# A streaming encoder step on one core: the normed row tile is no longer stored and reloaded, 117 expert rows move from VectorE to TensorE, and the order tables are changed

## The chip, the cores and the metric

The kernel runs on one core of a Trainium2 chip. The metric is the device time of one execution in microseconds (us); less is better. TensorE (PE) multiplies matrices, VectorE (DVE), ScalarE (ACT) and GpSimd (POOL) work on rows, SyncE (SP) only issues transfers. All five run their own instruction list in order and wait for one another through semaphores. All transfers share 16 DMA engines.

## The reference, cut to what matters

One layer for 1024 new frames (8 tiles of 128 rows, numbered 0 to 7) and 32 frames of a running stream (tile 8). What the change touches is the last part, a product-key expert layer. For every row 8 heads pick 16 experts each out of 16384, so 128 experts per row, and each expert is one row of u and one of v:

```python
x  = x + (sigmoid(gA) * a + sigmoid(gB) * b) @ w_o        # a: gated conv, b: differential attention
xn = rmsnorm(x, norm2_g)
# peer_ffn(xn): experts e (n, 128) and gates g (n, 128) from two top-16 searches per head
ue = jnp.take(u, e, axis=0)
h  = jax.nn.gelu(jnp.einsum('nkd,nd->nk', ue, xn))
ve = jnp.take(v, e, axis=0)
x  = x + jnp.einsum('nk,nkd->nd', g * h, ve)              # everything is fp32, d = 1024
```

## The kernel before

The 9 tiles go in three passes (tiles 0 to 2, 3 to 5, 6 to 8). A pass is first attention (`attend`, with its projections and the conv branch) and then the merge (`middle`): conv blocks, gates, output projections, `w_o`, the norm, and the query projection whose scores `find_tops` searches on VectorE. `routing` combines them into expert numbers, in units of 2 or 4 heads.

The expert layer is cut into **slots**. Slot q = 128 t + k is expert k of all 128 rows of tile t; there are 1056 of them (tile 8 takes 32, since its 32 rows are spread over four groups of partitions). For each slot GpSimd issues one indirect gather (`gather`, L737) that brings 128 rows of u and v, 8 KB each, into one of `RING` = 9 buffers. VectorE multiplies the u half with the normed rows and sums (`dot`, L1783), ScalarE applies gelu and the gate (`slot`, L1321 and L1325). Then the v half is added to the tile's sum in one of two ways, which `by_dve(q)` decides from the table `SHARED` (first slot, end, share, of how many):

- on TensorE: ScalarE makes a 64-wide diagonal of the weights (L1332), and TensorE multiplies it with the v half in four 64x64x512 matmuls that accumulate in two PSUM banks (`weigh`, L1077);
- on VectorE: one multiply-add over 128x1024 into `xa` (`add_row`, L1795), two slots later.

`SHARED` never takes the first 14 and the last 4 slots of a tile for VectorE (the first 4 in tile 0). The buffer is free for the gather of slot q + 9 when the v half is used. At the end of a tile TensorE adds `xa` into PSUM (`add_start`, L1091), and ScalarE copies the sum out and stores it.

`xa` begins a tile as the residual row x (DRAM `x1`), and `xb` holds the normed row (DRAM `xs`). In the merge of a pass VectorE adds the residual (`add_rows`), ScalarE squares, GpSimd takes the power -0.5 into `rx`, VectorE norms in place (`norm_rows`, L1747), and SP stores x to `x1` and the normed rows to `xs` at block 45 of the merge. ScalarE's queue loads the next tile's `xs` rows into the other half of `xb` at slot 64 of a tile (`load_row`), and `x1` into `xa` at slot 6, after the sum of the tile before has left it.

Passes 1 and 2 run between the slots. Each engine walks through the slot numbers from -340 on and puts in, ahead of the work of slot q, every step whose own position is not above q. The positions are written out by hand: `ATT` gives start and slots per step of the attention of a pass, `PLAN` gives where the merge starts and how many TensorE columns of it go to one slot, `UNIT_AT` gives start and spacing of each routing unit. So these numbers set the order of instructions on all engines; nothing is decided at run time.

Of the kernel before, what the change touches and what calls it, by code (L numbers as in the profile page):

```python
# [279 lines left out]
def build_tail(nc, A, keep):  # L280

    with ExitStack() as ctx:
# [363 lines left out]
        def _(pool):  # L646
# [105 lines left out]
        def _(pe):  # L752
# [175 lines left out]
            def middle(rb):  # L928
# [75 lines left out]
                def turn_rows(i):  # L1004

                    m = rows_of(tiles[i])
                    for h in range(2):
# [107 lines left out]
        def _(act):  # L1115
# [113 lines left out]
            def middle(rb):  # L1229
# [27 lines left out]
                def square_rows(i):  # L1257
# [691 lines left out]
```

## Time and profile before

| | before |
|---|---|
| median of 3 runs | 3828.57 us (3826.69 to 3834.05) |
| the profiled execution | 3828.75 us, span 3826.9 us |
| VectorE busy | 2519.1 us (66%) |
| TensorE busy | 3148.4 us (82%), mean granted clock 0.88 |
| ScalarE busy | 1457.2 us (38%) |
| GpSimd busy | 1497.4 us (39%) |
| moved by DMA | 1338.62 MB, mean 350 GB/s |
| slots | first dot at 594 us, last at 3814 us |

Busy shares are means over stages with different limits. The first 594 us are the first pass, without slots; from there to the end the slots run, and in most of it passes 1 and 2 beside them. What a change is worth has to be read in the stretch where it acts.

### The profile page before, as it was taken

The numbers are of one execution on the slowest core, as the hardware profiler recorded it, in microseconds if no ns is written. First come the engines' busy times: TensorE is split into PE (matmuls) and PEld (weight loads), VectorE is DVE, ScalarE is ACT, GpSimd is POOL, SyncE is SP. The second block draws the span as 40 slices with busy tenths as digits, with TensorE's granted clock in tenths as the row PEclk, the third lists the DMA queues.
The fourth block names the chain that finished last, engine by engine and source line by source line (L and its number), as shares of the span: only waits on it lengthen the run. The fifth ranks groups of instructions, "written<-read, shape, count | busy, mean of one in ns | idle before, by whom it ended". The sixth has DMA issues, their size and how long they took to land.

```text
span 3826.9 us, 46601 instructions
## 1 busy us (share of the span) xinstructions
PE 3148.4 (82%) x14585; PEld 1448.0 (38%) x14585; DVE 2519.1 (66%) x5860; ACT 1457.2 (38%) x4439; POOL 1497.4 (39%) x1411
## 2 busy tenths in 40 slices
PE   7999998788988999796888887778888866666666
PEld 4555555344434554352334342445424411111111
DVE  4332018888888864678777777886566965656664
ACT  3222002356662243323456555224433333333333
POOL 2110003355654432424545464443343343344442
PEclk9999999899988999897889898889998966666666
DMA  5223338799999999989999999999999999999998
GB/s 184 92 84 112 99 132 325 276 387 389 417 391 404 418 417 380 413 334 368 413 341 401 353 375 382 374 417 416 418 416 419 396 404 419 420 420 419 411 420 339
DMA packets 252390, 1338.62 MB, mean 350 GB/s; under 512 B 27280, under 2 KB 65968, under 8 KB 116720
## 3 DMA queue, kind: packets, MB, share of 16 engines
q0 software_dynamic: 152400, 1108.54, 71.1%
q1 hardware_dynamic: 94032, 214.18, 15.3%
q10 hardware_dynamic: 5712, 12.91, 0.9%
q8 instruction: 118, 1.93, 0.2%
q14 instruction: 128, 1.05, 0.1%
HBM read 1309.44 MB, written 26.10 MB: 349 GB/s over the span
## 4 chain that ended last, share of the span: by engine, by line
PE 46%; DMA 22%; DVE 16%; ACT 7%; issue 4%; DVEq 2%; ACTq 1%; POOL 1%; POOLq 0%
DMA mix<-in_peer_uv,tl_idx 11%; DMA ringx<-in_peer_uv,tl_idx 10%; PE tl_ps L1077 9%; PE tl_ps L983 9%; PE tl_ps L816 7%; PE tl_ps L1060 4%; PE tl_ps L964 3%; PE tl_ps L996 3%; PE tl_ps L881 3%; DVE ringx L1783 3%; DVE mix L1783 3%; PE tl_ps L791 2%; DVE xa L1795 2%; PE tl_ps L850 2%; DMA mix<-in_peer_uv,tl_itop 1%
## 5 line engine op out<-in xcount | busy, mean ns | idle before, releaser
L737 POOL DMA_INDIRECT ringx<-in_peer_uv,tl_idx x568 | 675.0, 1188 | 878.5 <-PE tl_ps L1077 589.6
L1077 PE MATMUL tl_ps<-ringx,tl_dg 64*64 64x512 f32 x3808 | 650.8, 770 | 292.2 <-ACT tl_dg L1332 287.4
L1783 DVE CUSTOM_DVE_ANT_0 ringx<-ringx,xb 128x1024 f32<-128x1024 f32 x585 | 708.6, 1221 | 277.2 <-DMA ringx<-in_peer_uv,tl_idx 246.1
L737 POOL DMA_INDIRECT mix<-in_peer_uv,tl_idx x456 | 543.3, 1191 | 827.1 <-PE tl_ps L1077 484.0
L1321 ACT ACTIVATE tl_hg<-tl_hd 128x1 f32<-128x1 f32 x1056 | 213.3, 202 | 1417.6 <-DVE tl_hd L1783 1406.1
L1783 DVE CUSTOM_DVE_ANT_0 mix<-mix,xb 128x1024 f32<-128x1024 f32 x471 | 571.1, 1222 | 244.5 <-DMA mix<-in_peer_uv,tl_idx 218.5
L1077 PE MATMUL tl_ps<-mix,tl_dg 64*64 64x512 f32 x2832 | 471.9, 749 | 231.7 <-ACT tl_dg L1332 227.4
L983 PE MATMUL tl_ps<-tl_xr,low 128*128 128x384 f32 (+1 forms) x1280 | 399.0, 466 | 8.3 <-DVE tl_xr L1709 8.3
L1077 PEld LDWEIGHTS tl_ps<-ringx,tl_dg 64*64 64x64 f32 x3808 | 120.4, 155 | 671.9 <-ACT tl_dg L1332 573.7
L1325 ACT ACTIVATE tl_hw<-tl_hg,tl_gw 128x1 f32<-128x1 f32 x1024 | 301.5, 294 | 74.8 <-issue 5.7
L983 PEld LDWEIGHTS tl_ps<-tl_xr,low 128*128 128x128 f32 x1280 | 242.7, 194 | 182.2 <-issue 53.1
L1332 ACT ACTIVATE tl_dg<-tl_eye,tl_hw 128x64 f32<-128x64 f32 x830 | 288.6, 348 | 59.3 <-issue 1.8
L816 PE MATMUL tl_ps<-low,tl_xr 128*128 128x384 f32 (+1 forms) x768 | 291.8, 527 | 2.7 <-ACT u L1191 2.4
L1077 PEld LDWEIGHTS tl_ps<-mix,tl_dg 64*64 64x64 f32 x2832 | 86.9, 152 | 515.1 <-ACT tl_dg L1332 450.0
L1060 PE MATMUL tl_ps<-tl_xr,low 128*128 128x384 f32 (+2 forms) x768 | 252.9, 467 | 1.5 <-ACTq L1275 1.5
L964 PE MATMUL tl_ps<-tl_xr,low 128*128 128x384 f32 (+1 forms) x768 | 236.4, 467 | 0.6 <-ACT tl_xr L1170 0.6
L816 PEld LDWEIGHTS tl_ps<-low,tl_xr 128*128 128x128 f32 (+1 forms) x768 | 134.5, 185 | 175.1 <-issue 98.9
L964 PEld LDWEIGHTS tl_ps<-tl_xr,low 128*128 128x128 f32 x768 | 150.4, 199 | 98.8 <-issue 30.4
L1060 PEld LDWEIGHTS tl_ps<-tl_xr,low 128*128 128x128 f32 x768 | 137.6, 192 | 130.0 <-issue 77.1
L1559 DVE TENSOR_REDUCE tl_nb<-tl_ps 128x1 f32<-128x128 f32 (+5 forms) x144 | 110.7, 805 | 101.0 <-PE tl_ps L795 58.5
L1716 DVE TENSOR_TENSOR u<-tl_ps,u 128x384 f32<-128x384 f32 (+1 forms) x48 | 25.1, 522 | 207.2 <-PE tl_ps L983 202.8
L1795 DVE SCALAR_TENSOR_TENSOR xa<-mix,tl_hw,xa 128x1024 f32<-128x1024 f32 x117 | 149.8, 1280 | 5.6 <-issue 4.9
(221 smaller groups left out, 3888.7 us busy)
## 6 DMA issues: line engine op xcount, KB each, us to landing
low<-in_wall SPq DMA_DIRECT2D x240, 512.0 KB, 7.8
low<-in_watt SPq DMA_DIRECT2D x60, 512.0 KB, 9.1
ringx<-in_peer_uv,tl_idx POOLq DMA_INDIRECT x568, 14.3
mix<-in_peer_uv,tl_idx POOLq DMA_INDIRECT x456, 13.7
ringx<-in_watt SPq DMA_DIRECT2D x12, 512.0 KB, 6.4
u<-in_x_prompt SPq DMA_DIRECT2D x8, 512.0 KB, 12.2
out_y_prompt<-xa ACTq DMA_DIRECT2D x16, 256.0 KB, 8.6
tl_xr<-in_ck_t SPq DMA_DIRECT2D x8, 512.0 KB, 7.9
```

Of the source, the lines that this page charges most:

```text
L737: nc.gpsimd.indirect_dma_start(out=ring[q % RING].rearrange("p a d -> p (a d)"), out_offset=None, in_=A["peer_uv"], in_offset=bass.Indirec ...
L816: last = nc.tensor.matmul(o, xn[:, c, i * P:i * P + n], w[:, :, c, :], start=(c == 0), stop=(c == DC - 1))
L881: last = nc.tensor.matmul(ps[:, (3, 5, 3)[k], 0:nr], w[:, c, :], xn[:, c, 0:nr], start=(c == 0), stop=(c == DC - 1))
L964: last = nc.tensor.matmul(ps[:, 2 + 3 * (cc % 2) + k, 0:n], w[:, c, :], xnr[:, c, 0:n], start=(c == 0), stop=(c == DC - 1))
L983: last = nc.tensor.matmul(ps[:, 2 + k, 0:n], w[:, c, :], src[k][:, c, 0:n], start=(c == 0), stop=(c == DC - 1))
L1060: last = nc.tensor.matmul(ps[:, 2 + qb % 2, cols], w[:, c, :], xT[:, c, cols], start=(c == 0), stop=(c == DC - 1))
L1077: last = nc.tensor.matmul(ps[half_of(h), b, :], dg[rows, npe(q) % DIAGS, :], ring[q % RING][rows, 1, h * 512:(h + 1) * 512], start=k == 0, ...
L1321: nc.scalar.activation(hg[:, j:j + 1], hd[:, j:j + 1], ACT.Gelu)
L1325: gate = nc.scalar.activation(hw[:, j:j + 1], hg[:, j:j + 1], ACT.Copy, scale=table(gw, tops, t)[:, k:k + 1])
L1332: nc.scalar.activation(dg[:, npe(q) % DIAGS, :], eye[:], ACT.Copy, scale=hw[:, j:j + 1]).then_inc(s["dg_done"], 1)
L1783: nc.vector.tensor_tensor_reduce(out=ring[q % RING][:, 0, :], in0=ring[q % RING][:, 0, :], in1=xb[:, t % 2, :], scale=1.0, scalar=0.0, op0 ...
L1795: nc.vector.scalar_tensor_tensor(out=xa[:], in0=ring[q % RING][:, 1, :], scalar=hw[:, k % TOPK:k % TOPK + 1], in1=xa[:], op0=ALU.mult, op1 ...
```

## The change

Four things change. (1) The normed rows are no longer stored and loaded, except those of tile 8. `xa` becomes two halves; at slot 64 of a tile ScalarE's queue loads the next tile's x into the other half, `rx` keeps a column per tile, and VectorE norms the tile into `xb` ahead of the tile's first dot. Tile 8's normed rows go into the place of the gain, `g2b`. The waits on `xs_out` go. (2) `SHARED` gives VectorE no slot in 0 to 170 and in 518 to 680; by the table VectorE adds 226 rows before and 109 after. (3) The third merge gets 1203 columns per slot for 1100 and the third attention 0.944 slots per step for 0.93; the second merge starts at 175.3 for 176.5. (4) Several routing units start or step differently.

```diff
-ATT = ((-330, 1.0), (29.5, 0.75), (366, 0.93))
+ATT = ((-330, 1.0), (29.5, 0.75), (366, 0.944))
-PLAN = ((-106.5, 1600, 1600, 7), (176.5, 1, 1750, 7), (549, 1, 1100, 7))
+PLAN = ((-106.5, 1600, 965, 7), (175.3, 1, 1750, 7), (549, 1, 1203, 7.0))
-SHARED = ((0,170,1,6),(170,300,3,4),(336,520,1,6),(520,680,2,3))
+SHARED = ((0, 170, 0, 6), (171, 299, 3, 4), (336, 519, 1, 6), (518, 680, 0, 3))
-UNIT_AT = ((-3.1, 0.2), (11.1, 1), (19.9, 1), (28.5, 1), (40, 3), (68, 3), (130, 4), (170, 5), (325, 3), (350, 3),
-           (394, 4), (450, 5), (514, 5), (560, 5), (742, 3), (774, 4), (850, 4), (900, 4), (950, 4), (985, 4))
+UNIT_AT = ((-3.1, 0.1), (11.1, 0.5), (19.9, 1), (28.5, 1), (40, 3), (68, 3), (130, 4), (170, 5), (325, 3.4), (350, 3), (394, 4.8), (450, 3.6), (511.7, 5), (560, 5), (742, 2.6), (775.6, 4), (850, 4), (900, 4), (951.4, 4), (984.0, 4))
...
-        rx = sb("rx", [P, 3])
+        rx = sb("rx", [P, NT + 1])
...
-                        for i, t in stored:
-                            sp.wait_ge(s["xn_done"], 3 * rb + i + 1)
-                            sp.dma_start(rows_in(A["xs"], t), X[:rows_of(t), i, :]).then_inc(s["xs_out"], 16)
+                        if rb + 1 == PASSES:
+                            sp.wait_ge(s["xn_done"], 3 * PASSES)
+                            sp.dma_start(rows_in(A["xs"], NT), X[:DEC, 2, :]).then_inc(s["xs_out"], 16)
...
-            def load_x1(t):
+            def load_row(t):
 
                 act.wait_ge(s["x1_out"], 48 * (t // 3 + 1))
-                act.dma_start(xa[:rows_of(t)], rows_in(A["x1"], t)).then_inc(s["xa_in"], 16)
-
-            def load_row(t):
-
-                act.wait_ge(s["xs_out"], 48 * (t // 3 + 1))
-                if t < NT:
-                    act.dma_start(xb[:, t % 2, :], rows_in(A["xs"], t)).then_inc(s["xb_in"], 16)
-                else:
+                if t > 1:
+                    act.wait_ge(s["y_out"], 32 * (t - 1))
+                act.dma_start(xa[:rows_of(t), t % 2, :], rows_in(A["x1"], t)).then_inc(s["xa_in"], 16)
+                if t == NT:
+                    act.wait_ge(s["xs_out"], 16)
                     for q in range(4):
-                        act.dma_start(xb[q * DEC:(q + 1) * DEC, t % 2, :], rows_in(A["xs"], t)).then_inc(s["xb_in"], 16)
+                        act.dma_start(g2b[q * DEC:(q + 1) * DEC, :], rows_in(A["xs"], t)).then_inc(s["xb_in"], 16)
...
-                if k == 6 and t:
-                    act.wait_ge(s["y_out"], 32 * t)
-                    load_x1(t)
...
                 if k == 0 and t:
-                    dve.wait_ge(s["xb_in"], 16 * t if t < NT else 16 * (NT + 3))
+                    dve.wait_ge(s["xa_in"], 16 * t)
+                if k == 0 and t == NT:
+                    dve.wait_ge(s["xb_in"], 64)
+                elif k == 0 and t:
+                    dve.drain()
+                    nc.vector.scalar_tensor_tensor(out=xb[:], in0=xa[:, t % 2, :], scalar=rx[:, t:t + 1], in1=g2b[:],
+                                                   op0=ALU.mult, op1=ALU.mult)
+                    dve.drain()
                 dve.wait_ge(landed[q % RING], 16 * (q // RING + 1))
```

In the order, the third merge on TensorE shows it best. Before, around slots 601 to 610 (L1077 are the matmuls of an expert row, L983 those of the merge):

```order
L1077 MATMUL tl_ps<-ringx,tl_dg 64x512 x4
L983 MATMUL tl_ps<-tl_xr,low 128x288 x11
L1077 MATMUL tl_ps<-mix,tl_dg 64x512 x4
L983 MATMUL tl_ps<-tl_xr,low 128x288 x12
L1077 MATMUL tl_ps<-ringx,tl_dg 64x512 x4
L983 MATMUL tl_ps<-tl_xr,low 128x288 x11
```

After, around slots 600 to 604 (L1074 are the expert row's, L980 the merge's):

```order
L1074 MATMUL tl_ps<-ringx,tl_dg 64x512 x4
L980 MATMUL tl_ps<-tl_xr,low 128x288 x4
L1074 MATMUL tl_ps<-ringx,tl_dg 64x512 x4
L980 MATMUL tl_ps<-tl_xr,low 128x288 x4
L1074 MATMUL tl_ps<-ringx,tl_dg 64x512 x4
L980 MATMUL tl_ps<-tl_xr,low 128x288 x4
L1074 MATMUL tl_ps<-mix,tl_dg 64x512 x4
L980 MATMUL tl_ps<-tl_xr,low 128x288 x4
L1074 MATMUL tl_ps<-mix,tl_dg 64x512 x4
L980 MATMUL tl_ps<-tl_xr,low 128x288 x5
```

Before, one slot in three stood on TensorE with 11 or 12 merge matmuls behind it; after, each slot does, with 4 or 5 behind it.

VectorE in the same pass, before, at slots 535 to 539, the end of the third attention (L1783 is a dot with its read-out, L1795 an added row):

```order
L1783 ISA ringx,tl_hd<-ringx,xb 128x1024
L1783 ISA tl_hd 128x1
L1795 SCALAR_TENSOR_TENSOR xa<-mix,tl_hw,xa 128x1024
L1783 ISA ringx,tl_hd<-ringx,xb 128x1024
L1783 ISA tl_hd 128x1
L1795 SCALAR_TENSOR_TENSOR xa<-mix,tl_hw,xa 128x1024
L1783 ISA ringx,tl_hd<-ringx,xb 128x1024
L1783 ISA tl_hd 128x1
L1559 TENSOR_REDUCE tl_nb<-tl_ps 32x1
```

And after, at slots 511 and 512, the change of tile (L1780 is the dot, L1776 the new norm):

```order
L1780 ISA ringx,tl_hd<-ringx,xb 128x1024
L1780 ISA tl_hd 128x1
L1612 TENSOR_SCALAR u<-u,tl_ro 32x128
L1776 SCALAR_TENSOR_TENSOR xb<-xa,tl_rx,tl_g2b 128x1024
L1780 ISA ringx,tl_hd<-ringx,xb 128x1024
L1780 ISA tl_hd 128x1
```

The added rows between the dots of the first excerpt are gone after the change, and one norm stands ahead of the first dot of each of the tiles 1 to 7.

## Rows read from the trace of the kernel before

**Rows 1.** The page's 40 equal slices of the span: DMA share and rate.

```profile
DMA  5223338799999999989999999999999999999998
GB/s 184 92 84 112 99 132 325 276 387 389 417 391 404 418 417 380 413 334 368 413 341 401 353 375 382 374 417 416 418 416 419 396 404 419 420 420 419 411 420 339
```

**Rows 2.** Stretches: us, busy us (instructions) per engine, granted clock, DMA share, GB/s.

```profile
core 0: us, PE busy (x) PEld busy (x) DVE busy (x) ACT busy (x) POOL busy (x), PEclk, DMA share, GB/s
594.00:937.00 343.00, 285.52 (x1482) 141.29 (x1481) 297.26 (x926) 156.11 (x462) 155.65 (x140) 0.94 0.88 352
937.00:1160.00 223.00, 197.21 (x1169) 94.79 (x1168) 179.84 (x382) 147.86 (x432) 135.34 (x131) 0.94 1.00 404
2292.00:2348.00 56.00, 44.63 (x260) 17.90 (x262) 37.64 (x91) 35.44 (x94) 26.53 (x27) 0.91 0.95 365
2348.00:2425.00 77.00, 43.46 (x196) 20.71 (x192) 66.95 (x109) 33.94 (x97) 39.56 (x30) 0.67 0.89 353
2425.00:2826.00 401.00, 329.66 (x1380) 192.88 (x1373) 290.21 (x501) 138.00 (x372) 158.70 (x128) 0.91 1.02 417
2898.00:2997.00 99.00, 97.54 (x563) 53.19 (x563) 77.12 (x316) 36.95 (x141) 39.82 (x35) 1.00 1.01 418
2997.00:3080.00 83.00, 64.68 (x393) 29.00 (x395) 76.18 (x272) 34.00 (x119) 36.03 (x32) 0.89 0.97 374
3080.00:3734.00 654.00, 417.69 (x2076) 74.06 (x2071) 389.60 (x796) 232.17 (x785) 267.86 (x260) 0.68 1.01 418
```

**Rows 3.** Dots (L1783, two instructions per slot) in three of these stretches.

```profile
594.00:937.00 343.00, 116.98 (x193) 0.94 0.88 352
...
2425.00:2826.00 401.00, 157.63 (x257) 0.91 1.02 417
...
3080.00:3734.00 654.00, 313.67 (x513) 0.68 1.01 418
```

**Rows 4.** Rows added by VectorE (L1795) in the stretches that lose them.

```profile
594.00:937.00 343.00, 19.22 (x15) 0.94 0.88 352
937.00:1160.00 223.00, 11.50 (x9) 0.94 1.00 404
...
2348.00:2425.00 77.00, 20.05 (x16) 0.67 0.89 353
2425.00:2826.00 401.00, 93.88 (x74) 0.91 1.02 417
```

**Rows 5.** DMA issues: out<-in, queue, count, KB each, us to landing.

```profile
x_rows<-u SPq DMA_DIRECT2D x7, 512.0 KB, 8.2
xs_rows<-u SPq DMA_DIRECT2D x7, 512.0 KB, 7.6
xb<-xs_rows ACTq DMA_DIRECT2D x7, 512.0 KB, 8.3
```

**Rows 6.** Groups by line: VectorE's added rows; and the norm, single instructions.

```profile
L1795 DVE SCALAR_TENSOR_TENSOR xa<-mix,tl_hw,xa 128x1024 f32<-128x1024 f32 x117 | 149.8, 1280 | 5.6 <-issue 4.9 <-ACT tl_hw L1325 0.4
...
L1747 DVE SCALAR_TENSOR_TENSOR xb<-xa,tl_rx,tl_g2b x1: 1283/1283/1283, 551.1 to 551.1; 128x1024 f32<-128x1024 f32 x1
```

**Rows 7.** TensorE in order of time, third merge: start us, us, instruction (two records per matmul).

```profile
2600.59 5.60 PE L983 MATMUL tl_ps<-tl_xr,low 128*128 128x288 f32 x22
2606.12 1.09 PE L1077 MATMUL tl_ps<-ringx,tl_dg 64*64 64x512 f32 x8
2607.14 2.21 PE L983 MATMUL tl_ps<-tl_xr,low 128*128 128x288 f32 x8
```

**Rows 8.** Waits from 2425 to 2826 us: total us, times, longest.

```profile
POOL ringx L737 <- DVE xa L1795: 92.9, 32, 6.6
POOL mix L737 <- DVE xa L1795: 82.6, 34, 10.2
...
PE tl_ps L1077 <- ACT tl_dg L1332: 51.7, 22, 4.8
```

More of the change, by code:

```diff
@@ L1010, in turn_rows @@
                             pe.wait_ge(s["xn_done"], 3 * rb + i + 1)
-                        rows = X[:m, i, :] if rb or i else xb[:, 0, :]
+                        rows = X[:m, i, :] if rb or i else xb[:]
                         for c in range(4 * h, 4 * h + 4):
@@ L1090, in add_start @@
                     rows = half_of(b)
-                    last = nc.tensor.matmul(ps[half_of(h), b, :], ident[rows, rows], xa[rows, h * 512:(h + 1) * 512],
+                    last = nc.tensor.matmul(ps[half_of(h), b, :], ident[rows, rows], xa[rows, t % 2, h * 512:(h + 1) * 512],
                                             start=False, stop=True, skip_group_check=True)
@@ L1109, in _ @@
                 for h in range(2):
-                    last = nc.tensor.matmul(ps[:DEC, 2 + h, :], sel[half_of(h), :], xb[half_of(h), 1, b * 512:(b + 1) * 512],
+                    last = nc.tensor.matmul(ps[:DEC, 2 + h, :], sel[half_of(h), :], xa[half_of(h), 1, b * 512:(b + 1) * 512],
                                             start=b == 0, stop=b == 1)
@@ L1262, in square_rows @@
                     act.wait_ge(s["x_done"], 3 * rb + i + 1)
-                    rows = X[:m, i, :] if rb or i else xa[:]
+                    rows = X[:m, i, :] if rb or i else xa[:, 0, :]
                     nc.scalar.activation(ps[:m, 2 + 2 * i:4 + 2 * i, :].rearrange("p a b -> p (a b)"), rows, ACT.Square,
@@ L1727, in add_rows @@
                         dve.wait_ge(s["w0_done"], 1)
-                    out = X[:m, i, :] if rb or i else xa[:]
+                    out = X[:m, i, :] if rb or i else xa[:, 0, :]
                     nc.vector.tensor_tensor(out, ps[:m, 2 + 2 * i:4 + 2 * i, :].rearrange("p a b -> p (a b)"), X[:m, i, :],
@@ L1735, in add_eps @@
                     dve.wait_ge(s["sq_done"], 3 * rb + i + 1)
-                    nc.vector.tensor_scalar(rx[:m, i:i + 1], ssx[:m, i:i + 1], EPS, None, ALU.add).then_inc(s["se_done"], 1)
+                    nc.vector.tensor_scalar(rx[:m, tiles[i]:tiles[i] + 1], ssx[:m, i:i + 1], EPS, None, ALU.add).then_inc(s["se_done"], 1)
                 def norm_rows(i):
@@ L1745, in norm_rows @@
                         dve.wait_ge(s["x1_out"], 48 * rb + 48)
-                    src, out = (X[:m, i, :], X[:m, i, :]) if rb or i else (xa[:], xb[:, 0, :])
-                    nc.vector.scalar_tensor_tensor(out=out, in0=src, scalar=rx[:m, i:i + 1], in1=g2b[:m],
+                    src, out = (X[:m, i, :], X[:m, i, :]) if rb or i else (xa[:, 0, :], xb[:])
+                    nc.vector.scalar_tensor_tensor(out=out, in0=src, scalar=rx[:m, tiles[i]:tiles[i] + 1], in1=g2b[:m],
                                                    op0=ALU.mult, op1=ALU.mult).then_inc(s["xn_done"], 1)
@@ L1780, in dot @@
                 if k == 0 and t:
-                    dve.wait_ge(s["xb_in"], 16 * t if t < NT else 16 * (NT + 3))
+                    dve.wait_ge(s["xa_in"], 16 * t)
[6 more added lines that the diff above has]
+                    dve.drain()
                 dve.wait_ge(landed[q % RING], 16 * (q // RING + 1))
-                nc.vector.tensor_tensor_reduce(out=ring[q % RING][:, 0, :], in0=ring[q % RING][:, 0, :], in1=xb[:, t % 2, :],
+                nc.vector.tensor_tensor_reduce(out=ring[q % RING][:, 0, :], in0=ring[q % RING][:, 0, :], in1=xb[:] if t < NT else g2b[:],
                                                scale=1.0, scalar=0.0, op0=ALU.mult, op1=ALU.add,
@@ L1790, in add_row @@
                 dve.wait_ge(s["hw_done"], ndve(q) + 1)
-                if t:
-                    dve.wait_ge(s["xa_in"], 16 * t)
                 if ndve(q):
                     dve.wait_ge(s["used_dve"], ndve(q))
-                nc.vector.scalar_tensor_tensor(out=xa[:], in0=ring[q % RING][:, 1, :], scalar=hw[:, k % TOPK:k % TOPK + 1],
-                                               in1=xa[:], op0=ALU.mult, op1=ALU.add).then_inc(s["used_dve"], 1)
+                nc.vector.scalar_tensor_tensor(out=xa[:, t % 2, :], in0=ring[q % RING][:, 1, :], scalar=hw[:, k % TOPK:k % TOPK + 1],
+                                               in1=xa[:, t % 2, :], op0=ALU.mult, op1=ALU.add).then_inc(s["used_dve"], 1)
             def tables():
@@ L1842, in _ @@
             dve.wait_ge(s["used_pe"], npe(LAST))
-            nc.vector.tensor_copy(xb[:, 1, :], acc[:, :])
+            dve.wait_ge(s["y_out"], 32 * NT)
+            nc.vector.tensor_copy(xa[:, 1, :], acc[:, :])
             nc.vector.drain().then_inc(s["acc_done"], 1)
```

21 lines of the change are left out of this document (9 added, 12 removed).

## The prediction

> **What bounds the kernel now.** Read first the two lines by slices [rows 1]. Until slice 6 DMA is a third busy; that is the first pass, which the change leaves almost alone. From then on the rate stands near 418 GB/s in most slices, and the gaps below it are where another engine holds the slots up. The same by stretches [rows 2]: from 3080 to 3734 us, where slots run alone, DMA has a share of 1.01 at 418 GB/s while TensorE is busy for 418 of 654 us and VectorE for 390. There 256.5 slots (513 dot instructions, two per slot, [rows 3]) take 2.55 us each, and only bytes can shorten that. The third merge, 2425 to 2826 us, is also at 417 GB/s with a share of 1.02: 128 slots at 3.13 us, the 0.58 us above 2.55 being mostly weight blocks. Below 418 lie 594 to 937 us (352 GB/s, VectorE busy for 297 of 343 us), 2292 to 2425 us (365 and 353 GB/s, in the second part VectorE for 67 of 77 us), and 2997 to 3080 us (374 GB/s, VectorE 76 of 83 us). In these three VectorE is the busiest engine. So: VectorE's time is worth something in some 560 us, bytes in most of the rest, TensorE's time wherever it comes near the DMA's.
>
> **Part 1, the normed rows.** Seven stores and seven loads of 512 KB go [rows 5]; tile 8's small ones stay. That is 14 x 0.524 = 7.34 MB, at 418 GB/s 17.5 us, the most it can give. By the code the loads stand at slots 64, 192, 320, 448, 576, 704 and 832, the stores near slots 20, 335 and 725. Four loads (192, 576, 704, 832) and the last two stores lie in stretches at 417 to 419 GB/s, where DMA sets the time: 6 x 1.25 = 7.5 us. The other eight lie where DMA has gaps. I take -8, bounds -7.5 and -17.5. The Trainium skill, "DMA: Bandwidth & Descriptors", section "Where 436 GB/s comes from", says that about 358 GB/s binds a core's transfers between HBM and on-chip memory; by it the 7.34 MB would be an estimated 20.5 us. The trace does not agree: it runs at 418 GB/s for 654 us [rows 2].
>
> In return VectorE norms seven tiles, 1.28 us each [rows 6], 9 us, with two drains about each, which I put at a quarter of a microsecond together, so 11 us at most. Behind the norm waits the tile's first dot, behind it gelu, the diagonal and TensorE's row. At most changes of tile (slots 256, 640, 768, 896) DMA is at its limit and the nine buffers cover a delay of 1.5 us; at 128, 384 and 512 VectorE is not the busiest engine. I take +3, bounds 0 and +11.
>
> **Part 2, slots 0 to 170 on TensorE.** In the first 343 us VectorE drops 15 rows, 19.2 us, in the next 223 us 9 rows, 11.5 us [rows 4]. In the first stretch VectorE is the limit; DMA alone would need 343 x 352/418 = 289 us. So up to 19 us can come back. TensorE gets 15 rows. What one costs is seen in a full stream [rows 7]: the merge's matmuls end at 2606.19 (2600.59 + 5.60), the next begin at 2607.14, so 0.95 us is taken out, and 15 rows are 14 us, laid into the 57 us in which it idles there. But TensorE's work there comes in chains through ScalarE and VectorE, so I take -14, bounds -19 and 0. In the second stretch DMA has a share of 1.00 and TensorE is busy for 197 of 223 us: 9 x 0.95 = 8.6 us of TensorE against 11.5 of VectorE, and DMA would need 404/418 of the time, 7.5 us less. I take 0, bounds -8 and +9.
>
> **Part 3, slots 518 to 551.** VectorE drops 16 rows, 20 us, from 2348 to 2425 us [rows 4]. At 418 GB/s that stretch and the one before it would be 12 and 7 us shorter. TensorE has room (43 of 77 us busy). I take -11, bounds -19 and 0.
>
> **Part 4, slots 552 to 680 in the third merge.** The 74 rows (94 us of VectorE) that leave here [rows 4] give nothing by themselves, since DMA is at its limit. GpSimd's waits of 93 and 83 us for those rows [rows 8] look like a prize and are not: a gather issued earlier only queues longer. The question is whether TensorE can carry 128 rows and a denser merge. A merge matmul of 288 columns is 5.53/11 = 0.503 us [rows 7]; 1203 columns per slot are 4.18 of them, 2.10 us, with one row 3.05 us per slot. DMA's need rises by the denser weights to 2.55 + 0.58 x 1203/1100 = 3.19 us per slot. So TensorE comes within 0.14 us of the limit, 18 us over 128 slots, and stays under it. That both can run full together is seen from 2898 to 2997 us, where every row is already on TensorE: it is busy for 97.5 of 99 us at a granted clock of 1.00, and DMA is at 418 GB/s [rows 2]. The denser merge moves no byte out of the kernel, so its weights come earlier and the gap behind it closes later: no gain here. For stalls I take +4, bounds 0 and +35 (below).
>
> **Part 5, the end of the third merge.** At 1203 columns per slot its 184 slots of columns become 168.5, so it ends 16 slots earlier, near slot 731. The searches that crowd VectorE from 2997 to 3080 us move into slots 696 to 735, where VectorE was 77 of 99 us busy [rows 2] and becomes as good as full; the 9 us that DMA loses in those 83 us (374 against 418) can come back, or move. I take -4, bounds -9 and +10.
>
> **Part 6, the other numbers.** The third attention gets 0.014 slots more per step, over 189 steps 2.6 slots later at its end; the units move by a few slots. No row prices these. I take -2, bounds -10 and +10.
>
> **Sum.** -8 + 3 - 14 + 0 - 11 + 4 - 4 - 2 = -32 us on the profiled execution's 3828.75 us, which lies 0.2 us above the median of the runs: 3797 us.
>
> **Rivals.**
>
> A, slower: TensorE becomes the bound of the third merge. For it speaks that rows and merge matmuls now alternate in every slot, and that TensorE waited 51.7 us for diagonals in that stretch [rows 8] with a third of the rows on it; a row that waits now holds up the merge behind it. The margin is gone when a row costs 1.09 instead of 0.95 us; each further 0.1 us costs 13 us. The rest of the sum, -36, is eaten at 1.37 us. At half clock a row would be 1.9; midway, at 1.5 us, a slot needs 3.60 us, 128 slots lose 128 x 0.41 = 52 us, and the kernel takes 3828.75 - 36 + 52 = 3845 us. Against it: the 99 us just named, and that waits of an engine that is early cost nothing. The Trainium skill, "TensorEngine Tiling (Array Packing)", section "Key Properties", says that a change of tiling mode drains TensorE, and rows in 64x64 tiles between 128x128 matmuls make two changes per row. In the trace the 0.95 us of [rows 7] holds both changes.
>
> B, no difference: VectorE's saved time is hidden because the chains (scores, exponentials, weights) set the pace of slots 0 to 170 and 512 to 551, not VectorE's sum. Then -8 and +3 are left, with the small terms about 3822 us. Against it: 297 of 343 us busy.
>
> C, faster still: every gap that VectorE leaves is filled and all 14 transfers count: -17.5 - 19 - 8 - 19 - 9 = -72.5, so 3756 us.
>
> **Numbers.** About 0.2% (7.7 us) is what a measurement of this kernel can tell from no change. Forecast 0.73, from 3765 to 3820 us; A 0.12; B 0.10; C 0.05. Faster is the forecast and C, 0.78; the same is B, 0.10; slower is A, 0.12. A range from 3758 to 3832 us leaves out A's most part and the edge of C, under 2 in 10.
>
> **What would show it.** Part 1: no transfer of the normed rows but tile 8's, seven norms of 1.28 us, no new wait of the dots. Parts 2 and 3: the 96 slots from 0 on in about 325 us at over 365 GB/s, slots 512 to 551 in about 122 us instead of 133. Part 4: slots 552 to 679 still near 415 GB/s with TensorE above 90% busy and a higher granted clock than 0.91; if DMA falls below 400 GB/s there with TensorE full, A has come. Part 5: DMA above 400 GB/s in slots 736 to 767. The forecast is wrong if a row costs TensorE over 1.37 us in the third merge, or if slots 0 to 95 take as long as before with VectorE less busy.

## The result and the profile after

| | kernel before | after the change |
|---|---|---|
| median of 20 runs each | 3832.32 us (3822.12 to 3838.79) | 3820.16 us (3806.21 to 3824.88) |
| ratio to before, 95% interval | 1 | 0.9964 [0.9956, 0.9972] |
| profiled execution: span | 3826.9 us | 3819.7 us |
| chain that ended last: PE, DMA, DVE | 46%, 22%, 16% | 59%, 17%, 11% |

The change makes the kernel 14 us faster (0.0036 x 3832; the interval is 11 to 17). Forecast were 32. One thousandth of the ratio is 3.8 us throughout.

The page's slices of after [rows 1] and its chain (second fence):

```profile
DMA  5223337799999999999999899999999999999998
GB/s 184 92 85 112 100 121 309 264 395 394 417 380 393 418 417 371 407 333 355 419 371 384 336 383 384 405 417 412 418 387 417 402 420 419 420 420 420 407 419 338
```

```profile
PE 59%; DMA 17%; DVE 11%; ACT 7%; issue 2%; DVEq 1%; ACTq 1%; POOL 1%; SPq 0%; POOLq 0%
```

From slice 33 on the rate is as before. The slices of slots 0 to 95 (6 to 9, counted from 0) have not moved up to 418 as Part 2 had it, and TensorE now holds 59% of the chain that ended last.

The stretches of after, cut at the same slots (0 to 95, 96 to 169, 512 to 551, 552 to 663, 664 to 703, 704 to 767, and most of the rest), columns as in [rows 2]:

```profile
594.90:941.00 346.10, 306.06 (x1641) 149.84 (x1640) 280.19 (x911) 163.62 (x480) 149.33 (x142) 0.94 0.90 351
941.00:1167.90 226.90, 203.59 (x1243) 96.33 (x1241) 172.40 (x379) 152.96 (x443) 121.39 (x129) 0.96 1.00 399
2299.30:2414.70 115.40, 91.24 (x557) 37.46 (x553) 87.84 (x181) 72.04 (x196) 60.16 (x54) 0.88 0.98 389
2414.70:2775.30 360.60, 358.90 (x1798) 187.38 (x1798) 182.15 (x397) 147.53 (x407) 127.77 (x112) 1.00 1.01 412
2775.30:2902.20 126.90, 119.13 (x588) 42.86 (x588) 67.15 (x165) 42.17 (x145) 53.52 (x48) 0.97 1.00 397
2902.20:3074.90 172.70, 142.40 (x847) 65.45 (x850) 143.47 (x515) 68.14 (x246) 79.67 (x69) 0.89 1.00 409
3074.90:3728.90 654.00, 419.29 (x2076) 76.01 (x2072) 392.13 (x798) 232.33 (x787) 263.38 (x257) 0.69 1.01 418
```

To compare the two traces I take the time in us from the dot of the first slot of a row to the dot behind its last slot, one profile each:

| slots | before | after | difference |
|---|---|---|---|
| 0 to 7 | 29.4 | 35.9 | +6.5 |
| 8 to 95 | 313.4 | 310.2 | -3.2 |
| 96 to 169 | 224.6 | 226.9 | +2.3 |
| 170 to 511 | 1130.7 | 1131.4 | +0.7 |
| 512 to 551 | 133.1 | 115.5 | -17.6 |
| 552 to 663 | 353.2 | 360.6 | +7.4 |
| 664 to 703 (`w_o` columns) | 120.0 | 126.9 | +6.9 |
| 704 to 767 | 181.9 | 172.7 | -9.2 |
| 768 to 1054 | 734.0 | 731.7 | -2.3 |

VectorE did get its relief: no added row in the stretches that lost them (first fence, the adds; [rows 4]), the dots as before (second fence; [rows 3]).

```profile
594.90:941.00 346.10, 0.00 (x0) 0.94 0.90 351
...
2414.70:2775.30 360.60, 0.00 (x0) 1.00 1.01 412
```

```profile
594.90:941.00 346.10, 116.67 (x192) 0.94 0.90 351
...
3074.90:3728.90 654.00, 315.00 (x514) 0.69 1.01 418
```

In slots 0 to 95 VectorE is busy for 280 us instead of 297, TensorE for 306 instead of 286, and the stretch is no shorter: slots 0 to 7 take 6.5 us more, for a reason shown under the first routing unit, and the other 88 only 3.2 less. The normed rows' transfers are gone but for tile 8's (DMA issues, [rows 5]), and the norm costs what it did [rows 6]:

```profile
x_rows<-u SPq DMA_DIRECT2D x7, 512.0 KB, 7.8
xa<-x_rows ACTq DMA_DIRECT2D x7, 512.0 KB, 7.8
...
tl_g2b<-xs_rows ACTq DMA_DIRECT2D x4, 128.0 KB, 9.1
...
xs_rows<-u SPq DMA_DIRECT2D x1, 128.0 KB, 5.4
```

```profile
L1776 DVE SCALAR_TENSOR_TENSOR xb<-xa,tl_rx,tl_g2b x7: 1283/1285/1286, 1033.7 to 3397.5; 128x1024 f32<-128x1024 f32 x7
```

In the third merge the waits have turned round: GpSimd waits for TensorE's rows instead of VectorE's [rows 8], and TensorE for nearly nothing. First the two longest of GpSimd's waits from 2414.7 to 2775.3 us, then all of TensorE's:

```profile
POOL ringx L734 <- PE tl_ps L1074: 127.5, 60, 3.5
...
POOL mix L734 <- PE tl_ps L1074: 104.5, 49, 3.2
```

```profile
PE tl_ps L1074 <- ACT tl_dg L1328: 2.8, 1, 2.8
PE tl_ps L993 <- DVE u L1708: 1.2, 1, 1.2
PE tl_ps L961 <- ACT tl_xr L1167: 0.5, 1, 0.5
```

TensorE in order of time in that stretch of after (two records per matmul), to set beside [rows 7]:

```profile
2614.54 1.09 PE L1074 MATMUL tl_ps<-ringx,tl_dg 64*64 64x512 f32 x8
2615.56 2.21 PE L980 MATMUL tl_ps<-tl_xr,low 128*128 128x288 f32 x8
2617.70 1.09 PE L1074 MATMUL tl_ps<-ringx,tl_dg 64*64 64x512 f32 x8
2618.72 2.69 PE L980 MATMUL tl_ps<-tl_xr,low 128*128 128x288 f32 x10
2621.34 1.09 PE L1074 MATMUL tl_ps<-ringx,tl_dg 64*64 64x512 f32 x8
```

From row to row it is 3.16 us with four merge matmuls and 3.64 with five. So a matmul in the stream is 0.48 us, and a row takes 3.16 - 4 x 0.48 = 1.24 us out of it. The prediction had 0.95: it read the gap between the bursts, and the slower start of the burst behind the row went into its 0.503 us per matmul. With 4.18 matmuls per slot this makes 4.18 x 0.48 + 1.24 = 3.25 us; 360.6/112 = 3.22 were measured.

### The profile page after: what moved, and what is told of

Its sections match the earlier page's. It is cut to its first block, busy times and chain, and to the rows that moved or that the text cites. A ratio compares the mean times of both kernels' runs of the same rounds, so it can differ in the third digit from the quotient of the medians.

```text
span 3819.7 us, 48470 instructions
## 1 busy us (share of the span) xinstructions
PE 3237.7 (85%) x15521; PEld 1454.4 (38%) x15521; DVE 2388.8 (63%) x5750; ACT 1498.9 (39%) x4560; POOL 1474.3 (39%) x1411
## 4 chain that ended last, share of the span: by engine, by line
PE 59%; DMA 17%; DVE 11%; ACT 7%; issue 2%; DVEq 1%; ACTq 1%; POOL 1%; SPq 0%; POOLq 0%
PE tl_ps L1074 13%; PE tl_ps L980 12%; PE tl_ps L813 8%; DMA mix<-in_peer_uv,tl_idx 7%; DMA ringx<-in_peer_uv,tl_idx 6%; PE tl_ps L961 6%; PE tl_ps L1057 5%; PE tl_ps L993 3%; PE tl_ps L878 3%; PE tl_ps L788 2%; DVE ringx L1780 2%; PE tl_ps L847 2%; DVE mix L1780 2%; DMA mix<-in_peer_uv,tl_itop 1%; ACT u L1141 1%
## 5 line engine op out<-in xcount | busy, mean ns | idle before, releaser
L734 POOL DMA_INDIRECT ringx<-in_peer_uv,tl_idx x568 | 666.0, 1173 | 920.2 <-PE tl_ps L1074 827.0
L1074 PE MATMUL tl_ps<-ringx,tl_dg 64*64 64x512 f32 x4248 | 694.1, 738 | 257.2 <-ACT tl_dg L1328 252.7
L734 POOL DMA_INDIRECT mix<-in_peer_uv,tl_idx x456 | 525.5, 1152 | 800.2 <-PE tl_ps L1074 654.5
L1780 DVE CUSTOM_DVE_ANT_0 ringx<-ringx,xb 128x1024 f32<-128x1024 f32 x568 | 686.2, 1222 | 213.6 <-DMA ringx<-in_peer_uv,tl_idx 203.9
L1074 PE MATMUL tl_ps<-mix,tl_dg 64*64 64x512 f32 x3328 | 540.9, 734 | 199.2 <-ACT tl_dg L1328 194.9
L1780 DVE CUSTOM_DVE_ANT_0 mix<-mix,xb 128x1024 f32<-128x1024 f32 x456 | 551.1, 1222 | 192.5 <-DMA mix<-in_peer_uv,tl_idx 183.9
L980 PE MATMUL tl_ps<-tl_xr,low 128*128 128x384 f32 (+1 forms) x1280 | 398.6, 461 | 0.0
L1074 PEld LDWEIGHTS tl_ps<-ringx,tl_dg 64*64 64x64 f32 x4248 | 131.3, 151 | 661.0 <-ACT tl_dg L1328 539.8
L1328 ACT ACTIVATE tl_dg<-tl_eye,tl_hw 128x64 f32<-128x64 f32 x947 | 329.4, 348 | 68.3 <-issue 2.6
L980 PEld LDWEIGHTS tl_ps<-tl_xr,low 128*128 128x128 f32 x1280 | 235.8, 190 | 187.2 <-issue 72.2
L1074 PEld LDWEIGHTS tl_ps<-mix,tl_dg 64*64 64x64 f32 x3328 | 102.8, 151 | 513.4 <-ACT tl_dg L1328 419.0
L1057 PEld LDWEIGHTS tl_ps<-tl_xr,low 128*128 128x128 f32 x768 | 137.5, 192 | 128.6 <-issue 75.9
L961 PEld LDWEIGHTS tl_ps<-tl_xr,low 128*128 128x128 f32 x768 | 143.0, 192 | 110.6 <-issue 47.4
```

Source lines behind the costliest of these rows:

```text
L734: nc.gpsimd.indirect_dma_start(out=ring[q % RING].rearrange("p a d -> p (a d)"), out_offset=None, in_=A["peer_uv"], in_offset=bass.Indirec ...
L961: last = nc.tensor.matmul(ps[:, 2 + 3 * (cc % 2) + k, 0:n], w[:, c, :], xnr[:, c, 0:n], start=(c == 0), stop=(c == DC - 1))
L980: last = nc.tensor.matmul(ps[:, 2 + k, 0:n], w[:, c, :], src[k][:, c, 0:n], start=(c == 0), stop=(c == DC - 1))
L1057: last = nc.tensor.matmul(ps[:, 2 + qb % 2, cols], w[:, c, :], xT[:, c, cols], start=(c == 0), stop=(c == DC - 1))
L1074: last = nc.tensor.matmul(ps[half_of(h), b, :], dg[rows, npe(q) % DIAGS, :], ring[q % RING][rows, 1, h * 512:(h + 1) * 512], start=k == 0, ...
L1328: nc.scalar.activation(dg[:, npe(q) % DIAGS, :], eye[:], ACT.Copy, scale=hw[:, j:j + 1]).then_inc(s["dg_done"], 1)
```

## The experiments

Each was timed 5 to 12 times beside the kernel before, and unless said otherwise it is the changed kernel with one edit. Ratios are to the kernel before. A time of a stretch is that of the run's one profile.

**The rows alone, and without the norm.** First the new handling of the rows with the four tables of before, then the same with the norm left out.

```diff
-ATT = ((-330, 1.0), (29.5, 0.75), (366, 0.944))
+ATT = ((-330, 1.0), (29.5, 0.75), (366, 0.93))
...
-SHARED = ((0, 170, 0, 6), (171, 299, 3, 4), (336, 519, 1, 6), (518, 680, 0, 3))
+SHARED = ((0,170,1,6),(170,300,3,4),(336,520,1,6),(520,680,2,3))
```

> The change's code with all four tables of before (ATT, PLAN, SHARED, UNIT_AT): only the normed rows are no longer stored and loaded, and VectorE norms a tile ahead of its first dot. Theory 'bytes': 14 transfers of 512 KB count where DMA is at its limit, so 5 to 17 us faster than before, 3815 to 3827 us, and the slots from 768 on about 1 to 2 us shorter. Rival 'hidden': the transfers lay in DMA's gaps and the seven norms of 1.28 us on VectorE cost what they bring: within 3 us of before.

> The normed rows neither stored nor loaded, with all tables of before, and the norm on VectorE left out as well, so tiles 1 to 7 use rows that are not normed. It shows the bytes without their price. Theory 'bytes at the limit': 7 to 12 us faster than before, 4 to 9 us of it more than with the norm. Rival 'norm is hidden': the same as with the norm, 0.9993 of before, and the bytes themselves are worth only 3 us.

Measured: 3828.83 us, 0.9993 [0.9984, 1.0002], and without the norm 3828.43 us, 0.9991 [0.9983, 1.0000]. So the 7.34 MB are worth some 3 us (by the intervals 6.5 at most) and the seven norms nothing that 5 us either way would show; neither can be told from nothing for certain. The 7.5 us of bytes that Part 1 counted in stretches at DMA's limit lie just outside both intervals.

**The early rows back on VectorE.**

```diff
-SHARED = ((0, 170, 0, 6), (171, 299, 3, 4), (336, 519, 1, 6), (518, 680, 0, 3))
+SHARED = ((0, 170, 1, 6), (171, 299, 3, 4), (336, 519, 1, 6), (518, 680, 0, 3))
```

> The change with VectorE adding one row in six again in slots 0 to 170 (25 rows, 32 us of VectorE, 24 us of TensorE). The prediction's step 'VectorE is the limit of slots 0 to 95': 10 to 20 us slower than the change in those slots. Theory 'round trips': slots 0 to 95 are paced by the way from TensorE over ScalarE and VectorE and back, and a row costs about as much on either engine: within 4 us of the change in slots 0 to 169.

Measured: 3826.33 us, 0.9983 [0.9974, 0.9992]. The move of these 25 rows is worth 0.0019, 7 us (their intervals make it 3 to 12), half of Part 2. Where the edit acts the profiles show less: slots 0 to 169 take 574.6 us with the rows back on VectorE and 573.0 with the change. That is what the theory of round trips expected, and not the 10 to 20 us of the prediction's step.

**Their tail alone back on VectorE**, the rows of slots 96 to 169 (10 by the table; the prediction's window showed 9).

```diff
-SHARED = ((0, 170, 0, 6), (171, 299, 3, 4), (336, 519, 1, 6), (518, 680, 0, 3))
+SHARED = ((0, 96, 0, 6), (96, 170, 1, 6), (171, 299, 3, 4), (336, 519, 1, 6), (518, 680, 0, 3))
```

> The change with the 9 rows of slots 96 to 170 back on VectorE; the 15 rows of slots 0 to 95 stay on TensorE. Theory 1 (the prediction's split: all of the early rows' gain lies in slots 0 to 95, those behind are a wash): same as the change within 2 us, ratio 0.996 to 0.997. Theory 2 (both parts gain in proportion to their number): 9/24 of the 7 us are lost, 2.7 us slower than the change, ratio 0.9971. Theory 3 (in slots 96 to 170, where DMA and TensorE are near their limits, the move costs): faster than the change by 2 to 6 us, ratio 0.995 to 0.9959.

Measured: 3814.93 us, 0.9964 [0.9951, 0.9977], the change's own ratio. The middle value is the prediction's split, 0 for these rows; the interval, 5 us either way, can't exclude the other two.

**Two prices: VectorE's time and TensorE's.** Three kernels take the trade apart. In the first the early rows are back on VectorE, but each adds 64 of its 1024 columns, so that neither engine has the work. The second keeps the change and gives VectorE 27 more instructions of 1.23 us with two drains each (25 were meant; the edit's condition also takes in two slots at the start of tile 1). The third keeps the change and issues the four matmuls of the 25 moved rows twice. The sums of the first and the third are not the reference's.

```diff
+                w = 64 if q < 170 else D
...
+                if 2 <= q < 172 and (q - 2) % 6 == 0 and 4 <= (q - 2) % SLOTS < SLOTS - 4:
+                    dve.drain()
+                    nc.vector.scalar_tensor_tensor(out=xb[:], in0=xb[:], scalar=1.0, in1=xb[:], op0=ALU.mult, op1=ALU.max)
+                    dve.drain()
...
-                for b, h in quarters:
+                for b, h in list(quarters) * (2 if q < 170 and q % 6 == 0 and (4 if t == 0 else 14) <= k < SLOTS - 4 else 1):
```

> The change with one row in six of slots 0 to 169 on VectorE again, but there only 64 of its 1024 columns are added: the sum leaves out the rest of 25 rows. So neither VectorE (1.28 us falls to about 0.2) nor TensorE (0.95 us) carries these rows. The prediction's step 'VectorE is the limit of slots 0 to 95': slots 0 to 95 are 12 to 18 us shorter than with all 25 rows on VectorE (346.2 us with the profile of that run). Theory 'TensorE and round trips': they are at most 6 us shorter, and slots 96 to 169, where TensorE is full, get shorter against the change by 2 to 8 us.

> The change with an extra VectorE instruction of 1.28 us (the normed rows against themselves, in place, same values) and two drains at the 25 places in slots 0 to 169 where VectorE used to add a row; TensorE keeps all rows. If VectorE's sum sets the pace of slots 0 to 95 as the prediction says, these slots get 15 to 24 us longer than the change's 346.2 us. If round trips set it, they get 2 to 8 us longer, since only those instructions that stand in a trip count.

> The change, with the four matmuls of each of the 24 rows that slots 0 to 169 moved to TensorE issued twice, so that these rows are added twice (the output is not the reference's). That is as much TensorE work again as the move brought, up to 24 x 0.95 = 23 us, and VectorE stays relieved. Theory 1 (TensorE's time in slots 0 to 170 costs about half of what it takes, and that is what the prediction left out in Part 2): 8 to 12 us slower than the change, ratio to the kernel before 0.9985 to 0.9996. Theory 2 (the rows go into TensorE's idle time, as the prediction had it, and the missing gain has another cause): same as the change, ratio 0.9956 to 0.9972.

Measured: 3807.78 us, 0.9934 [0.9921, 0.9947]; 3837.14 us, 1.0012 [1.0002, 1.0022]; 3830.01 us, 0.9997 [0.9988, 1.0006]. With the work on neither engine the kernel is 0.0049 (19 us) ahead of the one with it on VectorE and 0.0030 (11 us, 6 to 17) ahead of the change, which has it on TensorE. The doubled rows cost 0.0033 (13 us, 8 to 17), the VectorE load 18 us (14 to 23). So both engines' time counts there, and TensorE's rows take back more than half of what VectorE's relief gives.

The profiles agree in every sign, with smaller sizes in the slots that the edits touch:

| kernel | slots 0 to 95 | slots 96 to 169 | together, against the change |
|---|---|---|---|
| the change | 346.2 | 226.9 | |
| early rows back on VectorE | 349.9 | 224.7 | +1.6 |
| short adds, work on neither | 340.5 | 223.8 | -8.7 |
| doubled rows on TensorE | 348.7 | 228.8 | +4.4 |
| VectorE load | 358.3 | 228.7 | +14.0 |

Two more kernels that have the early rows on TensorE and this code unchanged in slots 0 to 169 (the late rows back and the merge at 1100 columns, below) take 574.1 and 571.3 us against the change's 573.0, so 2 us decide nothing here. By these times the relief of VectorE gives 10 us and the rows on TensorE take 9 back. Why the medians show about twice as much (19 and 11 us) stays open: the rest lies in slots that these edits do not touch.

The expectations had two theories for slots 0 to 95, and neither fits alone. The VectorE load makes them 12 us longer, between its 15 to 24 and its 2 to 8. The short adds make them 9 us shorter than with whole adds, between 12 to 18 and 6; the 346.2 us named there is the change's time, and whole adds take 349.9. The doubled rows bear out their first theory and exclude the second, that they go into idle time. What the short adds leave out with TensorE's matmuls, ScalarE's diagonals of these rows, is not priced apart; the doubled rows have no diagonals more.

The stretch of slots 0 to 95 with the early rows back, with the VectorE load, with the short adds and with the doubled rows, in this order:

```profile
596.70:946.60 349.90, 294.25 (x1525) 149.04 (x1525) 297.33 (x927) 158.88 (x466) 157.23 (x140) 0.94 0.88 345
```

```profile
597.40:955.70 358.30, 309.34 (x1645) 151.71 (x1645) 298.76 (x927) 164.18 (x481) 152.61 (x142) 0.94 0.89 341
```

```profile
596.40:937.00 340.60, 291.46 (x1526) 149.03 (x1525) 282.63 (x927) 158.60 (x465) 152.95 (x140) 0.94 0.89 353
```

```profile
598.70:947.40 348.70, 314.89 (x1761) 152.40 (x1761) 280.46 (x912) 162.82 (x479) 145.30 (x142) 0.96 0.90 349
```

From short adds over the change to doubled rows TensorE's busy time goes from 291 over 306 to 315 us and the stretch from 340.6 over 346.1 to 348.7, with VectorE within 3 us; though TensorE idles for 30 to 50 us in all three, longer rows lengthen it.

**The late rows back.** Slots 520 to 679 shared as before, two of three rows on VectorE.

```diff
-SHARED = ((0, 170, 0, 6), (171, 299, 3, 4), (336, 519, 1, 6), (518, 680, 0, 3))
+SHARED = ((0, 170, 0, 6), (171, 299, 3, 4), (336, 519, 1, 6), (520, 680, 2, 3))
```

> The change with VectorE adding two rows in three again in slots 520 to 680, the merge still at 1203 columns per slot. Theory 'two signs': slots 512 to 551 become 10 to 18 us longer than with the change (VectorE busy again), slots 552 to 679 15 to 21 us shorter (TensorE has room, DMA back at 417 GB/s), so the sum is within 8 us of the change. Rival 'relief only': the rows cost on VectorE 10 to 18 us in 512 to 551 and nothing comes back later: 10 us or more slower than the change.

Measured: 3824.96 us, 0.9984 [0.9974, 0.9993]; the late rows' move is worth 0.0020, 8 us (3 to 12). In its profile slots 512 to 551 take 124.9 us, and 664 to 703 take 120.2 instead of 126.9: the move wins ahead of the merge and loses at its `w_o` columns. In between it changes little. Slots 552 to 663 with the late rows back:

```profile
2419.00:2778.30 359.30, 305.12 (x1308) 187.94 (x1307) 257.75 (x458) 128.06 (x334) 136.86 (x113) 0.93 1.01 413
```

TensorE has 54 us less to do there than after the change and the stretch is 1.3 us shorter, with DMA at a share of 1.01: the transfers hold it at 1203 columns, not TensorE. So the 15 to 21 us expected back in slots 552 to 679 did not come; slots 552 to 703 gave 7.9.

**The denser merge undone, and all tables but `SHARED` undone.**

```diff
-PLAN = ((-106.5, 1600, 965, 7), (175.3, 1, 1750, 7), (549, 1, 1203, 7.0))
+PLAN = ((-106.5, 1600, 965, 7), (175.3, 1, 1750, 7), (549, 1, 1100, 7))
```

> The change with the third merge back at 1100 columns per slot; every expert row of slots 518 to 680 stays on TensorE. Theory 1 (the third merge has become TensorE's where the rows, the w_o weights and 1203 columns come together): TensorE needs 0.2 us less per slot, so slots 552 to 703 give back some 13 of the 14 us that they took longer in the changed kernel's profile; slots 704 to 767 lose their 9 us again, as the merge ends some 16 slots later. In all 0 to -8 us against the change, ratio to the kernel before 0.994 to 0.9965. Theory 2 (the denser merge is itself worth something, by the earlier end of the merge): slower than the change by 4 to 10 us, ratio 0.9975 to 0.999.

> The rows' part of the change and its new table of which rows go to TensorE; the tables for the third attention, the merges and the routing units as before. Theory 1 (the tables cost about 4 us, as the difference of the runs so far has it): rows -3, early rows -7, late rows -8, in all -18 us, ratio 0.9954, faster than the change by some 4 us; slots 0 to 7 then take 29 us as before the change and 664 to 703 stay near 120 us although all rows are on TensorE there. Theory 2 (the parts are not additive: all rows on TensorE need the denser merge and the moved units): -8 us or less, ratio 0.998 or more, with slots 552 to 703 longer than in the change.

Measured: 3817.02 us, 0.9970 [0.9959, 0.9981], and 3814.97 us, 0.9961 [0.9949, 0.9973]. Neither differs from the change by more than the intervals. Slots 552 to 663, 664 to 703 and 704 to 767 of the first:

```profile
2407.70:2763.60 355.90, 355.10 (x1807) 182.37 (x1808) 183.56 (x395) 147.79 (x404) 134.26 (x117) 1.00 1.01 415
2763.60:2884.70 121.10, 103.28 (x473) 30.94 (x475) 57.09 (x92) 42.79 (x136) 48.99 (x43) 0.92 1.00 403
2884.70:3069.10 184.40, 162.46 (x960) 81.75 (x960) 155.02 (x588) 70.31 (x259) 77.90 (x67) 0.94 0.99 397
```

At 1100 columns slots 552 to 703 are 10.5 us shorter than in the change and slots 704 to 767 are 11.7 us longer: the denser merge moves time and shows no gain. That the tables cost 4 us, as expected, isn't shown either: undoing them leaves the kernel 1 us faster, with 6 on either side. The second kernel differs from the one with the rows alone in `SHARED` only. It is 0.0032 (12 us) faster, and its profile says where: slots 0 to 169 are 3.6 us shorter, 512 to 551 14.3 shorter, 552 to 767 7.1 longer.

**The first routing unit back**, and with it **the `w_o` rows shared**: slots 648 to 679 again with two rows of three on VectorE.

```diff
-UNIT_AT = ((-3.1, 0.1), (11.1, 0.5),
+UNIT_AT = ((-3.1, 0.2), (11.1, 0.5),
```

```diff
-SHARED = ((0, 170, 0, 6), (171, 299, 3, 4), (336, 519, 1, 6), (518, 680, 0, 3))
+SHARED = ((0, 170, 0, 6), (171, 299, 3, 4), (336, 519, 1, 6), (518, 648, 0, 3), (648, 680, 2, 3))
```

> The change with one number put back: the first routing unit steps 0.2 slots again, not 0.1. Theory 'order on ScalarE': with 0.1 the exponential of the first unit stands ahead of the copies of the first query blocks on ScalarE, so TensorE waited 6.4 us for them at 583 us; with 0.2 the wait goes, slot 8 comes about 7 us earlier, and the kernel is 5 to 7 us faster than the change, about 3812 us. Rival 'caught up': the slots that come earlier only wait for something else before slot 96, and the time is that of the change within 2 us.

> The change with the first routing unit at 0.2 and VectorE taking two rows in three of slots 648 to 679, where the third merge multiplies with w_o. Theory 'TensorE is the bound there': slots 664 to 703, 126.9 us with the change and 120.0 before, come back to 118 to 122 us, slots 512 to 551 stay at 115.5, and the kernel is 4 to 9 us faster than the change, about 3812 us. Rival 'given back': TensorE's rows only move the wait, and the merge ends at the same time: within 2 us of the change.

Measured: 3816.53 us, 0.9961 [0.9946, 0.9975], and 3801.95 us, 0.9931 [0.9917, 0.9946]. The second beats both kernels, by 26 us and 13 us. The edit of `SHARED` alone is worth 0.0030, 11 us (4 to 19); 6.6 us of it are seen in slots 664 to 703, 126.4 us against 119.8. That stretch:

```profile
2760.40:2880.20 119.80, 105.42 (x459) 39.87 (x457) 81.86 (x179) 39.13 (x137) 50.98 (x46) 0.89 1.01 418
```

Beside after's 126.9 us at 397 GB/s: with TensorE relieved by 14 us the transfers are the limit again, at 418.

The unit's order is seen on ScalarE ahead of slot 0. In after the exponential of unit 0 (L1311) stands ahead of the query copies (L1298) and waits 11.50 us for VectorE:

```profile
587.63 1.28 ACT L1311 ACT_TABLE_LOAD   x1 [11.50 <-DVE tl_best L1481]
588.92 0.23 ACT L1311 ACTIVATE tl_best<-tl_best 128x32 f32<-128x32 f32 x1
589.06 0.36 ACT L1298 ACTIVATE tl_xr<-tl_ps 128x256 f32<-128x256 f32 x1
```

With the unit back (here in the kernel with the `w_o` rows shared) the copies go first:

```profile
581.51 0.38 ACT L1298 ACTIVATE tl_xr<-tl_ps 128x256 f32<-128x256 f32 x1 [3.89 <-PE tl_ps L1057]
...
590.06 1.28 ACT L1311 ACT_TABLE_LOAD   x1 [0.17 <-issue]
```

In after TensorE then waits 6.38 us for those copies:

```profile
589.76 0.58 PE L939 MATMUL tl_ps<-tl_ones,tl_xr 128*128 128x1 f32 x2 [6.38 <-ACTq L1304]
```

These are the 6.5 us of slots 0 to 7: they take 29.2 us in this kernel, and 29.3 to 29.5 in the four others that have the unit at 0.2 with all tables of before or all but `SHARED`. In the kernel with this one edit the copies go first too, but slots 0 to 7 took 33.3 us in its profile, as VectorE waited up to 5.2 us for a gather, and slot 8 came at 633.6 us against 630.8 with the change, not 7 us earlier as expected. That the 6.5 us reach the end is not shown: undoing the edit moved the median by 0.0003, within its interval.

## Why the prediction was right and where it was wrong

The sign was right, but 14 us came where 32 were forecast. That the time lay inside the range says little: it reached up to 3832 us and so took in no change at all. By part, with the medians of the runs:

| part | forecast | measured |
|---|---|---|
| 1, normed rows | -8 + 3 = -5 | -3 (rows alone) |
| 2, early rows | -14 + 0 | -7 (early rows back) |
| 3 and 4, late rows | -11 + 4 = -7 | -8 (late rows back) |
| 5 and 6, the other tables | -4 - 2 = -6 | +1 (rows and `SHARED` alone) |
| sum | -32 | -17; the kernel itself -14 |

The last two differ by less than the intervals of the parts. Of the missing 18 us some 7 lie in Part 2 and 7 in Parts 5 and 6.

**Part 2 is the step that failed.** It said that 15 rows on TensorE are "14 us, laid into the 57 us in which it idles there", and so gave TensorE's work no price in slots 0 to 95. The runs showed one: 11 and 13 us by the medians, 9 and 4 by slots 0 to 169 of the profiles. VectorE's relief alone was worth 19 us by the medians and 10 by the profiles, so most of it was given back. The prediction named this sign of being wrong itself, slots 0 to 95 as long as before with VectorE less busy: 346 us against 343, where it had 325, and 339.5 to 342.5 in the three kernels that have the early rows on TensorE and the first unit as before. So of rival B the half on slots 0 to 170 came near, that VectorE's saved time is hidden there; the half on slots 512 to 551 did not. Neither engine is full here. TensorE's largest wait in slots 0 to 95, for the diagonals that ScalarE makes behind VectorE's dots, has shrunk but is still there (before, then after; total us, times, longest):

```profile
PE tl_ps L1077 <- ACT tl_dg L1332: 37.2, 26, 4.2
```

```profile
PE tl_ps L1074 <- ACT tl_dg L1328: 25.6, 16, 4.5
```

So time added to either engine lengthens the stretch by a part of it: 33 us of VectorE cost 18 us by the medians and 14 by the profile, 21 us of TensorE 13 and 4. The part names these chains and takes 5 us off for them; it should have charged the rows. At 83% busy TensorE's idle time was not to be had for nothing. That waiting in turn is the reason fits these numbers, but no run lengthens or shortens the chain itself.

**Parts 5 and 6 were mis-sized**, -6 where the runs give about nothing. The denser merge's gain in slots 704 to 767 came (-9.2, its lower bound), and the prediction's sentence that the weights only come earlier holds; but it is paid in slots 552 to 703, which take 10.5 us less at 1100 columns. Part 4's own 3.19 us of DMA per slot, 0.06 above the 3.13 of before, was 7 us over 112 slots that no term charged. Part 6 looked at no order on ScalarE, where the first unit's place cost 6.5 us in the profile.

**Part 3 was right, and Part 4 was wrong about the place.** Slots 512 to 551 gave 17.6 us where 11 were taken; 9.4 (late rows back) to 14.3 (`SHARED` alone) of it are the rows'. Slots 552 to 703 cost 14.3 us where 4 were taken. Part 4's "one row 3.05 us per slot" was 3.25 us by the rows of after, above the 3.19 of DMA, and 3.22 were measured. By its formula rival A then charges (1.24 - 1.09) x 128 = 19 us, which is near the 14.3, but that is luck: in slots 552 to 663 the late rows back gave 1.3 us, and with them on VectorE a slot still took 3.21 us, DMA's time. TensorE became the limit only in slots 664 to 703, at the `w_o` columns, where it was busy for 119 of 127 us and DMA fell to 397 GB/s; there its rows cost 6.7 us. So rival A came true in 40 slots of 152. That the two parts' sum of -7 meets the measured -8 is luck as well. The granted clock did rise, from 0.91 to 1.00 in slots 552 to 663. The Trainium skill, "TensorEngine Tiling (Array Packing)", section "Key Properties", says that a change of tiling mode drains TensorE. The runs fit it, at an estimated 0.4 us per row (last section). The prediction's sentence that the 0.95 us holds both changes was wrong: part of the cost stands in the burst behind the row.

**Part 1 was right in direction**, and its upper bound of 17.5 us, on which rival C rested, is excluded by the run of the rows alone.

What stays open: whether the 6.5 us ahead of slot 8 reach the end, why the medians price the early rows about twice as high as the profiles' slots do, and how the last 3 us between the parts and the whole are split.

## What to carry to other kernels

When work moves from the fullest engine to a second one, charge the second engine too: where neither is full all the time, as here, an idle share need not be free. Double the moved work there, or leave it out on both, to get the two prices. Take the price of an interleaved instruction from the cycle of the whole pattern at two burst lengths, not from the gap it leaves. To learn whether an engine is the limit of a stretch, relieve it there: TensorE was busy for 359 of 361 us in slots 552 to 663, and 54 us less of it gave 1.3. Then look for the one stretch where the receiving engine is the limit, and leave the work there where it was: here that took the gain from 14 to 26 us, with the first unit put back too.

## What the runs showed of the hardware that was not expected

The doubled rows allow an estimate of what the change of tiling mode costs. TensorE in that kernel, a doubled row and a single one between the same kind of matmuls:

```profile
661.75 1.95 PE L1074 MATMUL tl_ps<-mix,tl_dg 64*64 64x512 f32 x16
663.63 2.85 PE L1057 MATMUL tl_ps<-tl_xr,low 128*128 128x384 f32 x8
666.41 1.09 PE L1074 MATMUL tl_ps<-ringx,tl_dg 64*64 64x512 f32 x8
667.43 0.91 PE L1057 MATMUL tl_ps<-tl_xr,low 128*128 128x384 f32 x2
```

Four more 64x64x512 matmuls without a change of mode take 1.88 - 1.02 = 0.86 us; a row of four between 128-wide matmuls takes 1.24 out of the stream, by the cycles of the third merge above. So going into the small tiles and back costs an estimated 0.4 us per row. Whether it is the change of mode or something else in the switch, such as the first weights, no run separates.

The 20 runs of the changed kernel spread over 19 us. The profiles show one place that varies as much: slots 384 to 511, in the third attention, took 419 to 436 us in kernels whose instructions there are nearly the same. There TensorE waits for weights by very different amounts; with the early rows back (first fence) and with the late rows back (second), total us, times, longest:

```profile
PE tl_ps L813 <- DMA low<-in_watt: 13.7, 2, 9.9
```

```profile
PE tl_ps L813 <- DMA low<-in_watt: 0.6, 1, 0.6
```

The first dot, too, came anywhere from 593 to 600 us. So a single pair of profiles here (7 us apart in span for a change worth 14) says little about the sum, for which medians over many runs are needed. A stretch ahead of that place repeats better: slots 0 to 95 took 345.0 to 347.1 us in the four kernels that have the same code there.
